# Activation sums of a seven-product matmul moved from VectorE to GpSimd, with the roundings and the norm steps around them moved to other tiles

## What was changed

GpSimd makes the four activation sums of each pass in eight additions and subtractions (it rebuilds all four quarters from hi + lo; before, two of them were read from the normed activation), between its second and third load of the residual. VectorE loses its six. The rounding of the sums (four operations of ScalarE, `sums_hi`, and four of VectorE, `sums_lo`) moves from tile 4 into tile 3: on ScalarE ahead of the val weight's rounding and the gelu, on VectorE behind that weight's subtraction and ahead of the product of gelu and val. The steps of the post-norm, residual and pre-norm move two tiles earlier. At the seam from f = 2 to f = 3 TensorE waits, before the first u block, for the last read of the seven products and for the last `h_made`; before, it waited there for the read before the last, and for the last one only ahead of the val block. GpSimd's residual loads no longer wait for the sums.

```diff
-        PE_FFN = ({3: "sum", 9: "Sum"}, {3: "sum", 13: "Sum"})
-        DVE_SEVEN = ({1: ("f0",), 2: ("f1",), 7: ("a0", "a1"), 9: ("a2", "a3")}, {})
-        DVE_AMID = {6: ("s0", "s1"), 8: ("s2", "s3"), 10: ("F0",), 12: ("F1",), 14: ("n0a", "n0b"), 16: ("l0a", "l0b"),
-                    18: ("n1a", "n1b"), 20: ("l1a", "l1b")}
-        ACT_SEVEN = ({1: ("sq1",), 3: ("root",), 9: ("Sq0",), 10: ("Sq1",), 13: ("Root",), 15: ("hi0",), 19: ("hi1",)},
+        PE_FFN = ({3: "sum", 9: "Sum"}, {3: "sum", 11: "Sum"})
+        DVE_SEVEN = ({1: ("f0",), 2: ("f1",), 5: ("a0", "a1"), 7: ("a2", "a3")}, {})
+        DVE_AMID = {4: ("s0", "s1"), 6: ("s2", "s3"), 8: ("F0",), 10: ("F1",), 12: ("n0a", "n0b"), 14: ("l0a", "l0b"),
+                    16: ("n1a", "n1b"), 18: ("l1a", "l1b")}
+        ACT_SEVEN = ({1: ("sq1",), 3: ("root",), 7: ("Sq0",), 8: ("Sq1",), 11: ("Root",), 13: ("hi0",), 17: ("hi1",)},
                      {0: ("sq0",)})
@@ pe_ffn_tile
             elif t == 0 and seven(f - 1, FG - 1):
-                pe.wait_ge(vp_read, 8 * SEVENS[f - 1, FG - 1] - 1)
+                pe.wait_ge(vp_read, 8 * SEVENS[f - 1, FG - 1])
+                pe.wait_ge(h_made, TILE[f - 1, FT - 1, len(CHUNKS[1 - X]) - 1])
...
             pe.wait_ge(w_lo, BLK["val", f, t] + 1)
-            if t == 0 and seven(f - 1, FG - 1):
-                pe.wait_ge(vp_read, 8 * SEVENS[f - 1, FG - 1])
@@ pe_ffn
-                if t in (4, (10, 14)[f // 2]) and (t == 4 or f < 3):
+                if t in (4, (10, 12)[f // 2]) and (t == 4 or f < 3):
@@ dve_ffn
-            def act_sums(f, k):
...
             def sums_lo(f, i):
                 n = WX[f % 2] // 2
-                dve.wait_ge(t_hi, 10 * SEVEN.index(f) + 6 + i + 1)
+                dve.wait_ge(t_hi, 12 * SEVEN.index(f) + 8 + i + 1)
@@ seven_tile, t even
-                        if t == 4 and m >= 4 * far and m % far == 0:
-                            sums_lo(f, m // far - 4)
@@ plain tiles of VectorE
-                if f in SEVEN and 1 <= t <= 3:
-                    for k in (2 * t - 2, 2 * t - 1):
-                        act_sums(f, k)
                 if f % 2 or t:
                     rest_after(dve, ("val", f, t))
+                if f in SEVEN and t == 3:
+                    for i in range(4):
+                        sums_lo(f, i)
                 product(f, t)
@@ act_ffn
             def sums_hi(f):
                 n = WX[f % 2] // 2
                 for i in range(4):
-                    act.wait_ge(t_hi, 10 * SEVEN.index(f) + 6)
+                    act.wait_ge(t_hi, 12 * SEVEN.index(f) + 8)
                     nc.scalar.activation(TH[:, i, :, 0:n], TR[:, i, :, 0:n], ACT.Copy).then_inc(t_hi, 1)
...
-                if f == 3 and t == 10:
+                if f == 3 and t == 8:
                     act_y_store(act)
                 if t % 2 == 0:
-                    if t == 4:
-                        sums_hi(f)
                     gelu(f, t)
@@ plain tiles of ScalarE
+                if f in SEVEN and t == 3:
+                    sums_hi(f)
                 act.wait_ge(val_full, VALS[f, t, n - 1])
                 if X or t:
                     round_after(act, ("val", f, t))
@@ GpSimd
+        def gp_act_sums(gp, f):
+            X, n = f % 2, WX[f % 2] // 2
+            N = SEVEN.index(f)
+            if N == 0:
+                gp.wait_ge(dn_full, DN[2, 0])
+                gp.wait_ge(kw_out, 16 * 20)
+            else:
+                gp.wait_ge(vp_full, 7 * SEVENS[f - 1, FG - 1])
+            gp.wait_ge(al_done, 2 * ACTS[3, "pre", X])
+            for i, (half, j) in enumerate(((0, 0), (0, 1), (1, 1), (1, 0))):
+                k = slice(half * KH, half * KH + KH)
+                nc.gpsimd.tensor_tensor(TP[:, i, :, 0:n], AH[X][:, k, tokens(X, j)].bitcast(fp32),
+                                        AL[X][:, k, tokens(X, j)].bitcast(fp32), ALU.add).then_inc(t_hi, 1)
+            W, D_ = [TP[:, i, :, 0:n] for i in range(4)], [TR[:, i, :, 0:n] for i in range(4)]
+            gp.wait_ge(t_hi, 12 * N + 4)
+            nc.gpsimd.tensor_tensor(D_[0], W[0], W[1], ALU.subtract).then_inc(t_hi, 1)
+            nc.gpsimd.tensor_tensor(D_[2], W[1], W[2], ALU.subtract).then_inc(t_hi, 1)
+            gp.wait_ge(t_hi, 12 * N + 6)
+            nc.gpsimd.tensor_tensor(D_[1], D_[2], W[0], ALU.subtract).then_inc(t_hi, 1)
+            gp.wait_ge(t_hi, 12 * N + 7)
+            nc.gpsimd.tensor_tensor(D_[3], W[3], D_[1], ALU.add).then_inc(t_hi, 1)
...
             for i, X in PASSES[1:]:
-                if i >= 3 and (i, X) != (3, 0):
-                    gp.wait_ge(t_hi, 10 * (i - 3) + 6)
-                for y in range(4):
+                f = {(3, 1): 2, (4, 0): 3}.get((i, X))
+                for y in range(2):
                     h_load(gp, i, X, y)
+                if f is None:
+                    for y in range(2, 4):
+                        h_load(gp, i, X, y)
+                else:
+                    gp_act_sums(gp, f)
+                    for y in range(2, 4):
+                        h_load(gp, i, X, y)
                 if i < 4:
                     h_store(gp, i, X)
```

## The computation

```python
def rms_norm(x, g):
    y = x * rsqrt(mean(x * x, axis=-1) + EPS)
    return y * g

# ConvFFN: D_MODEL = 1024, D_FF = 2816, CONV_W = 3
u   = a @ w_up[:, :D_FF]          # gate branch
val = a @ w_up[:, D_FF:]          # value branch
c   = causal depthwise conv of width 3 over u, plus bias
h   = gelu_tanh(c) * val
out = h @ w_down
h_residual = h_residual + rms_norm(out, g_post)
```

## Where the time went without the edit

| | |
|---|---|
| time, median of 3 runs | 2569.62 us (2568.32 to 2570.28) |
| the profiled execution's own time | 2568.32 us |
| its span | 2566.5 us |
| busy: TensorE, VectorE, ScalarE, GpSimd | 2434.8 us (95%), 1752.6 (68%), 1190.4 (46%), 44.1 (2%) |
| mean granted TensorE clock | 0.986 of full speed |
| start of pass f = 2 (tiles 0 to 5) | about 1780 to 1865 us of the span |
| start of pass f = 3 (tiles 0 to 5) | about 2134 to 2245 us of the span |

### Its profile

The page is one execution under the profiler, slowest core; times in us unless marked ns, Lnnn a source line. Parts: engine busy times, 40 slices in busy tenths (PEclk is TensorE's granted clock), DMA queues, the critical chain, the costliest instruction groups (busy, mean ns, idle before and its releaser), DMA issues. The chain is left out here.

```text
span 2566.5 us, 38650 instructions
## 1 busy us (share of the span) xinstructions
PE 2434.8 (95%) x15615; PEld 2140.6 (83%) x15615; DVE 1752.6 (68%) x3158; ACT 1190.4 (46%) x1884; POOL 44.1 (2%) x66
## 2 busy tenths in 40 slices
PE   7999999989999999999998899989899999999996
PEld 4777989877888889999996677767788889999996
DVE  5667576676766556766656655665888887787777
ACT  4655454454343334343325766764534544433343
POOL 0000000000000000000000000000000000000000
PEclk9999999999999999999999999989999999999998
DMA  4222223332433332423323242221333333233322
GB/s 160 66 66 91 83 79 108 120 108 88 161 102 117 105 99 89 134 75 99 109 83 92 96 126 64 85 79 54 92 116 134 99 99 99 84 106 124 99 91 98
DMA packets 88205, 255.24 MB, mean 99 GB/s; under 512 B 12963, under 2 KB 30540, under 8 KB 86092
## 3 DMA queue, kind: packets, MB, share of 16 engines
q1 hardware_dynamic: 68956, 202.45, 24.9%
q0 software_dynamic: 5792, 28.05, 3.4%
q10 hardware_dynamic: 13280, 22.28, 2.6%
HBM read 225.93 MB, written 26.74 MB: 98 GB/s over the span
## 5 line engine op out<-in xcount | busy, mean ns | idle before, releaser
L513 PE MATMUL banks<-act_hi,w_lo 128*128 128x272 f32 (+1 forms) x2520 | 834.5, 331 | 18.9 <-DVE act_lo L2634 7.3
L513 PE MATMUL banks<-act_hi,w_hi 128*128 128x272 f32 (+1 forms) x2520 | 819.8, 325 | 0.0
L513 PE MATMUL banks<-act_lo,w_hi 128*128 128x272 f32 (+1 forms) x2520 | 818.3, 325 | 0.0
L490 ACT ACTIVATE w_hi<-w_raw 128x1024 fp32r<-128x1024 f32 x366 | 382.5, 1055 | 575.2 <-PE banks L536 302.0
L496 DVE TENSOR_TENSOR w_lo<-w_raw,w_hi 128x1024 fp32r<-128x1024 f32 x366 | 444.2, 1221 | 235.9 <-ACT w_hi L490 235.6
L513 PEld LDWEIGHTS banks<-act_hi,w_lo 128*128 128x128 f32 x2520 | 477.3, 189 | 74.0 <-issue 24.6
L513 PEld LDWEIGHTS banks<-act_lo,w_hi 128*128 128x128 f32 x2520 | 478.0, 190 | 36.5 <-issue 1.7
L513 PEld LDWEIGHTS banks<-act_hi,w_hi 128*128 128x128 f32 x2520 | 476.7, 189 | 37.5
L548 DVE TENSOR_TENSOR acc<-acc,banks 128x272 f32<-128x272 f32 (+1 forms) x624 | 314.3, 518 | 182.8 <-PE banks L536 180.4
L536 PE MATMUL banks<-h_hi,w_lo 128*128 128x272 f32 (+1 forms) x1056 | 346.9, 328 | 21.9 <-DVE w_lo L496 8.3
L536 PE MATMUL banks<-h_lo,w_hi 128*128 128x272 f32 (+1 forms) x1056 | 345.4, 327 | 0.0
(11 more groups left out here) (275 smaller groups left out, 3430.3 us busy)
## 6 DMA issues: line engine op xcount, KB each, us to landing
w_raw<-wall SPq DMA_DIRECT2D x366, 512.0 KB, 3.5
normed<-h_scratch POOLq DMA_DIRECT2D x20, 352.0 KB, 4.1
h_scratch<-acc POOLq DMA_DIRECT2D x3, 2176.0 KB, 7.9
h_scratch<-acc POOLq DMA_DIRECT2D x3, 2048.0 KB, 7.8
gstates<-state ACTq DMA_DIRECT2D x4, 1024.0 KB, 6.4
gla_s<-gstates ACTq DMA_DIRECT2D x4, 1024.0 KB, 7.1
bias<-bias_scratch ACTq DMA_DIRECT2D x28, 128.0 KB, 2.9
bias_scratch<-bias_rows ACTq DMA_DIRECT2D x8, 383.0 KB
```

What stands on the lines that cost most here:

```text
L490: nc.scalar.activation(WH[:, b % RING, 0:n], raw(b), ACT.Copy).then_inc(w_hi, 1)
L513: last = nc.tensor.matmul(PS[:, bank, 0:n], w, a[X][:, k, o:o + n], start=(k == 0 and first), stop=(k == KT - 1 and w is wh and a is AH))
```

## Timing with the edit

Run time went up by 1.1%.

The changed kernel takes 2597.26 us (median of 4 runs, 2594.68 to 2599.16) against 2568.97 us before (2567.29 to 2570.28): ratio 1.011, 95% interval 1.0092 to 1.0128, so 28 us slower. The forecast was 2583 us, range 2573 to 2594.

The account below looks back on a forecast made before the run. TensorE, 95% busy, was taken to bound the kernel, so only the ends of its few waits count; 7.5 + 8 + 4 + 1.4 - 6.5 = about +14 us gave 2583 us, range 2573 to 2594.

Parts of the forecast that it names:

- unless they slow VectorE: GpSimd's eight operations: some 45 us before they are needed, so their speed should matter little, with this one unpriced exception.
- The wait for h_lo: Tile 3's roundings delay h_lo, needed by tile 4's down products: about 7.5 us in f = 2, 8 in f = 3.
- 2.4 us of sums that leave it: Tile 3, chain ending with h_lo: VectorE sums leaving it were subtracted, with its idle time, from the added roundings' delay.
- the slow clock behind the gaps: Behind the two new TensorE gaps, the granted clock drops, costing about 2 us each.
- The gain from a freed VectorE: At two pass starts, six fewer VectorE operations each return about 2.4 + 1.8 us, perhaps 2.5 of clock: about 6.5.
- The wait at the seam: At the seam from f = 2 to f = 3, TensorE waits for a product, about 1.4 us.

## Review

### Why the prediction was right in direction and half the size

The forecast was 2583 us, +14; the kernel took 2597.26 us, +28.3. The loss has two causes. The larger was forecast: eight roundings ahead of the chain that TensorE waits for in tile 3 (with them and the norm steps back in their old tiles, the kernel took 2579.6 us, 17.7 less). The other was not: the sums on GpSimd hold up VectorE (with the sums back on VectorE, the kernel took 2588.16 us, 9.1 less).

**The main cause of the miss: GpSimd's additions hold up VectorE.** The forecast said that GpSimd's eight operations have 45 us before they are needed, so that their speed matters little "unless they slow VectorE", and gave this condition no price. This is the step that failed. They were indeed early enough: in f = 2 they ended at 1805.6 us, and the roundings that need them began at 1839.2. But while they ran, VectorE operations with two SBUF operands that followed one another took about 2 us more each (w_lo 3.5 in place of 1.2 us), and VectorE stands ahead of TensorE at both pass starts: in f = 2 one of its waits for w_lo went from 1.4 to 8.4 us, while the next one fell from 4.9 to 0.7. The same eight operations added to the kernel before, with nothing using their results, cost 16.6 us (2568.83 to 2585.47). Cut into pieces of a quarter, the same work added about 0.5 us to a VectorE operation in place of 2, and 10.3 us to the kernel in place of 16.6. So VectorE waits for the end of one GpSimd instruction; a share of bandwidth would have slowed it as much by the quarters as by the whole. The Trainium skill states such a rule (SBUF — State Buffer, "Who interferes with whom"): the two engines share one pair of ports, which is an exclusive lock; a VectorE instruction with two SBUF inputs contends with a GpSimd instruction that reads SBUF, not with one that only writes it, and one with at most one SBUF input, outside its two-port modes, does not contend. The trace agrees: the product with a PSUM operand kept 0.67 us, and w_lo beside memsets 1.23 us.

**The wait for h_lo, forecast at 7.5 and 8 us, was 7.0 and 8.3 us; the size was right, but not its working.** In f = 2 four roundings of ScalarE (3.89 us) and four subtractions of VectorE (4.62 us) were put into a chain with 0.3 us of slack. The forecast took from their 8.6 us the idle time of the chain and 2.4 us of sums that leave it, which gives 6.2 us at most and not 7.5. The sums were never in that chain: with them back on VectorE, it idled 4.9 us behind them in tile 3 of f = 2, and the two waits for h_lo were 16.5 us in all, against 15.3 in the changed kernel. So only about 1.3 us of idle time came off the 8.5 us, and h_lo came 7.2 us later, beyond the 3.2 us by which the kernel was behind by then. That the figure came out close is in part luck. From tile 3 to tile 5 each pass lost 9.0 us, 18 us for both; less the waits, about 3 us of it are left for the slow clock behind the gaps (0.50 over the 4 us read in f = 2), forecast at 4. The stretch from which the forecast read that clock (1808 to 1812 us of the kernel before, 0.51) lay for 2.9 of its 4 us inside the 4.9 us wait; in the stretch behind it, 1811 to 1815 us, it was 0.51 too.

**The gain from a freed VectorE, forecast at 6.5 us, was 5.3 us.** With the sums left out of the kernel before, TensorE's 4.9 us wait fell to 2.7 and its 1.8 us wait to 0.5 (2563.49 against 2568.83 us). The changed kernel has no net gain at the start of f = 2, it lost 3.0 us there: GpSimd takes more from VectorE than the six sums had.

**The wait at the seam, forecast at 1.4 us, was 1.5 us** with the sums back on VectorE. In the changed kernel it was 3.4 us, as the product that it waits for ran beside GpSimd and took 2.61 in place of 0.69 us.

**The norm steps moved two tiles earlier had no term in the forecast; they do cost time when tile 4 is full.** With the roundings alone put back, the kernel took 2590.75 us, 11 us more than with the norm steps put back as well (6.5 us more by the two profiled executions; the runs of the slower kernel lay 6 us apart). The subtractions and the scale steps then met in tile 4, and TensorE waited 3.5 us there for w_lo in place of 0.7. How much the moved steps cost in the changed kernel itself, where the roundings stand in tile 3, was not measured apart.

Taken singly, the parts are 18 (roundings, with what the norm steps add in tile 4) + 16.6 (GpSimd beside VectorE) + 1.5 (seam) - 5.3 (sums off VectorE) = 30.8 us, against 28.3 measured. They are not quite additive; a likely reason, not tested, is that GpSimd costs less beside a VectorE that has no sums of its own. With roundings and norm steps as before, the sums on GpSimd with the seam wait cost 10.9 us net, where 16.6 + 1.5 - 5.3 gives 12.8.

### What to carry to other kernels

Moving work from VectorE to GpSimd frees VectorE only if the two seldom meet: count the VectorE operations with two SBUF operands in the stretch where GpSimd will run, and add to each up to the length of one GpSimd instruction (here 2.4 us, for an operation that had taken VectorE 1.2 us). If it must run there, short instructions can help: cut in four, the same work cost 10.3 us in place of 16.6, but all of that was saved at one of the two pass starts, as GpSimd's own chain became half as long again. To place it where VectorE waits or reads PSUM is the other way, which no run here tried. And before moving an operation within an engine's order, look for the chain that ends the next TensorE wait: 8.5 us of small operations put into a chain with 0.3 us of slack made TensorE wait 7.0 us.

### What the runs showed of the hardware

- An addition of 128x1024 float32 took GpSimd 2.42 us where VectorE did not interfere (1.22 us on VectorE), and up to 3.4 us where it did. Both engines lose: VectorE's 1.2 us operation took 3.5.
- The price hardly depends on the size of VectorE's operation: 1.9 to 2.4 us for operations of 0.16 to 1.3 us that followed another and were held up. A copy of 128x2 took 2.38 us in place of 0.16, and 0.70 with GpSimd's work cut in four. It has a single SBUF input; the Trainium skill (SBUF — State Buffer, "Who interferes with whom") names copies among the instructions that can take the shared ports, and the trace agrees.
- VectorE's busy time rose by 13.9 us with twelve operations fewer: the wait for the other engine is counted inside the instruction, so the profile shows it as busy time of VectorE and not as idle time.
